# Queries of heads 2 to 7 of an expert stage as one fp32 product, without hi/lo splits of their weights

**Profiler page.** How to read it: one execution, slowest core, us unless ns; L and a number is a source line. 1 busy time by engine, 2 the same in 40 slices (tenths; PEclk the granted TensorE clock), 3 DMA queues, 4 the chain that set the end, 5 groups by cost and what they waited for, 6 DMA issues and landing times.

```text
span 4011.2 us, 40608 instructions
## 1 busy us (share of the span) xinstructions
PE 3028.1 (75%) x14588; PEld 2242.0 (56%) x14588; DVE 2637.7 (66%) x4567; ACT 1227.7 (31%) x1807; POOL 1049.0 (26%) x1133
## 2 busy tenths in 40 slices
PE   8999999989999899999999953443437973433335
PEld 7897888958887588888786641111113661111111
DVE  5655666656665566664664587778784577778776
ACT  4444444334443344444442321111102231111110
POOL 2000000000000000000000066666663046666665
PEclk9999999999999999999999976676768986767668
DMA  6624555434554356552555289999998279999998
GB/s 208 211 109 142 189 192 187 167 110 158 194 180 147 107 163 203 172 201 74 172 188 183 90 320 359 364 356 354 360 385 297 78 269 362 349 359 363 367 364 330
DMA packets 411557, 940.72 MB, mean 235 GB/s; under 512 B 24656, under 2 KB 207472, under 8 KB 411392
## 3 DMA queue, kind: packets, MB, share of 16 engines
q0 software_dynamic: 150800, 547.19, 36.3%
q1 hardware_dynamic: 259744, 390.09, 28.9%
q10 hardware_dynamic: 848, 1.31, 0.1%
HBM read 937.45 MB, written 1.05 MB: 234 GB/s over the span
## 4 chain that ended last, share of the span: by engine, by line
PE 58%; DVE 26%; issue 5%; another core or an unknown queue 4%; POOL 3%; DMA 2%; ACT 1%; DVEq 0%; SPq 0%; POOLq 0%; ACTq 0%
PE pair L872 16%; DVE wide_ring L2289 10%; PE pair L874 8%; DVE pair L2329 6%; PE pair L680 6%; PE pair L682 6%; PE pair L681 6%; PE pair L774 4%; PE pair L751 4%; DVE deep_ring L2289 3%; POOL wide_ring L2461 2%; PE pair L759 1%; PE pair L810 1%; DMA wide_ring<-in_ffn_w_gate_up 1%
## 5 line engine op out<-in xcount | busy, mean ns | idle before, releaser
L872 PE MATMUL pair<-x_both,wide_hi 128*128 128x512 f32 x2752 | 973.9, 398 | 0.4
L1255 PE MATMUL pair<-wide_ring,arena 128*128 128x512 f32 x816 | 446.4, 696 | 678.1 <-issue 478.5
L1614 DVE TENSOR_TENSOR wide_lo<-wide_ring,wide_hi 128x2048 fp32r<-128x2048 f32 x228 | 521.8, 2289 | 490.2 <-ACT wide_hi L1334 485.1
L874 PE MATMUL pair<-x_both,wide_lo 128*128 128x256 f32 x2752 | 772.1, 281 | 0.0
L1255 PEld LDWEIGHTS pair<-wide_ring,arena 128*128 128x128 f32 x816 | 171.9, 222 | 948.6 <-issue 868.8
L2440 POOL TENSOR_TENSOR small<-small,minus_half 128x1 f32<-128x1 f32 (+2 forms) x42 | 28.3, 673 | 2404.5 <-DVE small L1736 2138.4
L872 PEld LDWEIGHTS pair<-x_both,wide_hi 128*128 128x128 f32 x2752 | 517.0, 188 | 130.0 <-issue 4.2
L1334 ACT ACTIVATE wide_hi<-wide_ring 128x2048 fp32r<-128x2048 f32 x228 | 435.9, 1912 | 487.4 <-DMA wide_ring<-in_ffn_w_gate_up 320.8
L874 PEld LDWEIGHTS pair<-x_both,wide_lo 128*128 128x128 f32 x2752 | 519.7, 189 | 2.3
L2289 DVE CUSTOM_DVE_ANT_0 wide_ring<-wide_ring,pair 128x1024 f32<-128x1024 f32 x408 | 491.3, 1210 | 27.2 <-issue 25.7
L2461 POOL DMA_INDIRECT wide_ring<-in_peer_v,pk_idx x408 | 394.2, 966 | 244.2 <-issue 107.3
(11 more groups left out here) (337 smaller groups left out, 5251.9 us busy)
## 6 DMA issues: line engine op xcount, KB each, us to landing
wide_ring<-in_ffn_w_gate_up SPq DMA_DIRECT2D x176, 1024.0 KB, 9.6
deep_ring<-in_ffn_w_down SPq DMA_DIRECT2D x88, 1024.0 KB, 5.0
wide_ring<-in_sb_w_qkv SPq DMA_DIRECT2D x12, 2048.0 KB, 12.4
wide_ring<-in_w_in SPq DMA_DIRECT2D x12, 2048.0 KB, 9.6
wide_ring<-in_peer_w_q SPq DMA_DIRECT2D x8, 2048.0 KB, 13.9
wide_ring<-in_moba_w_qkv SPq DMA_DIRECT2D x6, 2048.0 KB, 13.0
deep_ring<-in_sb_w_o SPq DMA_DIRECT2D x8, 1024.0 KB, 7.5
deep_ring<-in_w_out SPq DMA_DIRECT2D x8, 1024.0 KB, 7.5
```

Source lines behind the costliest of these rows:

```text
L872: mm(o[:, 0:2 * TOK], hi, x_both[:, k].rearrange("p a t -> p (a t)"), start=k == 0, stop=k == KT - 1, skip_group_check=True)
L874: ins = mm(o[:, 0:TOK], lo, x_hi[:, k], start=False, stop=k == KT - 1, skip_group_check=True)
L1255: ins = mm(acc[t][h][:, :], pk_diag[:, s % 2, k], row_at(ph, row)[:, h * 512:(h + 1) * 512], start=first, stop=last, skip_group_check=True)
L1614: V.tensor_tensor(wide_lo[:, split_at(ph, j)], half_panel(ph, wide_ring[:, slot], j), wide_hi[:, split_at(ph, j)].bitcast(F32), ALU.subtra ...
```

**Old kernel.**

- median time of three runs: 4008.57 us (4008.26 to 4012.03)
- the profiled execution's own time: 4012.94 us
- its span: 4011.2 us
- TensorE matmul / weight load busy: 75% / 56% of the span
- VectorE busy: 66%
- ScalarE busy: 31%
- GpSimd busy: 26%
- all DMA queues: 940.72 MB, mean 235 GB/s
- `L1614` VectorE, all low parts of wide weights: 228 of 2289 ns mean
- `L1334` ScalarE, all high parts of wide weights: 228 of 1912 ns mean

**Computes.**

```python
def peer(xn, w_q, keys1, keys2, u, v):
    q = (xt @ w_q).reshape(T, PEER_HEADS, 2, PEER_HALF)        # 8 heads, 2 x 128
    s1 = jnp.einsum('thd,nd->thn', q[:, :, 0], keys1)
    s2 = jnp.einsum('thd,nd->thn', q[:, :, 1], keys2)
    v1, i1 = lax.top_k(s1, PEER_TOPK)                          # 16 of 128
    v2, i2 = lax.top_k(s2, PEER_TOPK)
    cand = (v1[..., :, None] + v2[..., None, :]).reshape(T, PEER_HEADS, PEER_TOPK * PEER_TOPK)
    sc, ci = lax.top_k(cand, PEER_TOPK)                        # 16 experts of 16384
    ...
    ub = jnp.take(u, eb, axis=0)                               # one row of 1024 per pick
    hb = jax.nn.gelu(jnp.einsum('tkd,td->tk', ub, xb), approximate=False)
    vb = jnp.take(v, eb, axis=0)
    return jnp.einsum('tk,tkd->td', gb * hb, vb)
```

**Change tried.** Heads 0 and 1 keep their splits. For heads 2 to 7 no high or low parts are made. VectorE writes the normed input once as fp32 (`xT`, the sum of its two parts), and TensorE multiplies it in fp32 with the weights as loaded. Heads 2 and 3 are read from their panel in the ring; ScalarE copies the weights of heads 4 to 7 into a free part of `arena` (`pk_query`), and their two panels are released to the rows by those copies. The order in which the rows take the panels' slots becomes 0, 2, 3, 1.

```diff
+ROW_PANELS = (0, 2, 3, 1)
-    "peer": dict(wide_hi=8, wide_lo=8, wide=8, wide_read=8, resid=4),
+    "peer": dict(wide_hi=2, wide_lo=2, wide=8, wide_read=8, resid=4),
+        pk_query = cut(6144, 2, 2, KT * 2 * P).rearrange("p a b (k m n) -> p a b k m n", k=KT, m=2)
...
-            panel = (ph.at["wide"] // 2 + (slot - DEEPROWS) // 4) % GSLOTS
+            panel = (ph.at["wide"] // 2 + ROW_PANELS[(slot - DEEPROWS) // 4]) % GSLOTS
...
# TensorE, queries(h)
-                    pe.wait_ge(S["wide_lo"], at["wide_lo"] + h + 1)
+                    if h < 2:
+                        pe.wait_ge(S["wide_lo"], at["wide_lo"] + h + 1)
+                    elif h < 4:
+                        await_wide(ph, 1)
+                        pe.wait_ge(S["x_whole"], i + 1)
+                        panel = half_panel(ph, wide_ring[:, (at["wide"] // 2 + 1) % GSLOTS], j)
+                    else:
+                        pe.wait_ge(S["q_kept"], 4 * i + h - 3)
+                        panel = kept_query(ph, h)
...
                         for c in range(KT):
+                            if h >= 2:
+                                ins = mm(work[j][:, m * TOK:(m + 1) * TOK], panel[:, c, m], xT[:, c],
+                                         start=c == 0, stop=c == KT - 1)
+                                continue
...
                 queries(0)
                 key_scores(0)
                 queries(1)
-                for h in range(2, PK_HEADS):
+                key_scores(1)
+                queries(2)
+                for h in range(3, PK_HEADS):
                     queries(h)
                     key_scores(h - 1)
# ScalarE
+                def keep_query(h):
+
+                    g = at["wide"] // 2 + h // 2
+                    act.wait_ge(wide_in[g % GSLOTS], 16 * wide_dmas[g])
+                    act.wait_ge(S["wide"], at["wide"] + h // 2 - 1)
+                    A_(kept_query(ph, h), half_panel(ph, wide_ring[:, g % GSLOTS], h % 2),
+                       ACT.Copy).then_inc(S["q_kept"], 1)
...
-                copy_q(0)
-                copy_scores(0)
-                next_split(0)
-                for h in range(1, PK_HEADS):
-                    next_split(h)
+                for h in range(2):
                     copy_q(h)
-                    if h > 1:
-                        copy_scores(h - 1)
-                    if h in (1, 4):
-                        gates(h // 4)
+                    copy_scores(h)
+                    keep_query(4 + 2 * h)
+                    keep_query(5 + 2 * h)
+                gates(0)
+                copy_q(2)
+                gates(1)
+                for h in range(3, PK_HEADS):
+                    copy_q(h)
+                    copy_scores(h - 1)
                 copy_scores(PK_HEADS - 1)
# VectorE
-                split_head(1)
-                pick(0, 0, 4)
-                split_head(2)
-                pick(0, 4, PICK_STAGES)
-                split_head(3)
-                split_head(4)
-                pick(1, 0, 7)
-                split_head(5)
-                pick(1, 7, PICK_STAGES)
-                split_head(6)
+                wide_half(ph, 0, 1)
...
+                V.tensor_tensor(xT[:], x_hi.bitcast(F32), x_lo.bitcast(F32),
+                                ALU.add).then_inc(S["x_whole"], 1)
+                pick(0, 0, PICK_STAGES)
+                pick(1, 0, PICK_STAGES)
                 for s in range(STEPS):
                     for n in range(BURST):
-                        if s == 0 and n == 3:
-                            split_head(7)
                         dot(s, n)
# GpSimd, what the first 20 rows wait for
-                    elif k < ROWSLOTS:
+                    elif k < DEEPROWS + 4:
 
-                        pool.wait_ge(S["wide_lo"], ph.at["wide_lo"] + 2 * ((k - DEEPROWS) // 4 + 1))
+                        pool.wait_ge(S["wide_lo"], ph.at["wide_lo"] + 2)
+                    elif k < ROWSLOTS - 4:
+
+                        pool.wait_ge(S["q_kept"], 4 * i + 2 * ((k - DEEPROWS) // 4))
+                    elif k < ROWSLOTS:
+
+                        pool.wait_ge(S["wide"], ph.at["wide"] + 4)
```

More of the change, by code:

```diff
@@ L398, in build @@
             "xn_copied",
+            "x_whole",
+            "q_kept",
             "row_used",
@@ L466, in ds, with kept_query @@
             return bass.ds(at, n)
+        def kept_query(ph, h):
+            return pk_query[:, h % 2, split_at(ph, h // 2 - 2)]
         def row_at(ph, k):
@@ L1548, in product_keys @@
                 A_(pair[1][:], xn[:, 0], ACT.Copy).then_inc(S["xn_copied"], 1)
-                def next_split(h):
-                    if h + 2 < PK_HEADS:
-                        wide_half(ph, (h + 2) // 2, h % 2)
                 def copy_q(h):
@@ L2275, in product_keys @@
                 row_sum = pair[3]
-                def split_head(h):
-                    wide_half(ph, h // 2, h % 2)
                 def pick(s, first, last):
@@ L2349, in add_mixed @@
                         V.tensor_tensor(r, acc[t][h][:, :], r, ALU.add).then_inc(S["resid"], 1)
-                split_head(1)
-                pick(0, 0, 4)
-                split_head(2)
-                pick(0, 4, PICK_STAGES)
-                split_head(3)
-                split_head(4)
-                pick(1, 0, 7)
-                split_head(5)
-                pick(1, 7, PICK_STAGES)
-                split_head(6)
+                wide_half(ph, 0, 1)
+                normed = phases[ph.n - 1].at
+                dve.wait_ge(S["moved_even"], normed["moved_even"] + 2)
+                dve.wait_ge(S["moved_odd"], normed["moved_odd"] + 2)
+                V.tensor_tensor(xT[:], x_hi.bitcast(F32), x_lo.bitcast(F32),
+                                ALU.add).then_inc(S["x_whole"], 1)
+                pick(0, 0, PICK_STAGES)
+                pick(1, 0, PICK_STAGES)
                 for s in range(STEPS):
                     for n in range(BURST):
-                        if s == 0 and n == 3:
-                            split_head(7)
                         dot(s, n)
```

**Effect.** New time over old: 1.0050, so close to no change.

The changed kernel took 4029.18 us (median of 8 runs, 4022.04 to 4034.02) against 4007.62 us (8 runs): a ratio of 1.0050, with a 95% interval of 1.0039 to 1.0061. It is slower by some 20 us where 14.6 us less were forecast. The profiled execution took 4028.12 us (span 4026.4 us); the one before took 4012.94 us (span 4011.2 us). Three of the 27 executions behind the last two experiments ran at a lower granted clock and took over 4950 us, and no ratio uses them.

The account below looks back on a forecast made before the run. Gathers bound each expert stage: 7.7 us idle DMA time filled plus 2.3 us earlier start less about 2.3 us gives 7.7 us. Two stages give 15 us, 14.6 kept: 3994 us, range 3987 to 4002 us.

Parts of the forecast that it names:

- the gathers bound a stage: In a running expert stage, DMA engines are busy 0.96 of the time at 364 GB/s, VectorE 392 of 500 us.
- 7.7 us of unused DMA time: In a stage's first 25 us of gathers, 252 GB/s move 6.3 MB, which would take 17.3 us at 364 GB/s.
- the 2.3 us that the sum took off: Per-stage deduction of about 2.3 us until the first bytes flow and for what the DMA engines never fill.
- splits on VectorE stretch GpSimd's issues: At a stage's start, GpSimd's first issues take 2.84 and 1.99 us beside VectorE's splits, against 0.94 undisturbed.
- The first gather 2.3 us earlier: Removing a 2.27 us split from the picks of step 0 lets GpSimd's first issue come 2.3 us earlier.
- The first dot product some 10 us earlier: VectorE's first dot product, at 2326.85 us before, can come some 10 us earlier, so buffers aren't released late.
- The sum of 7.7 us a stage: Gain per expert stage: 7.7 us idle DMA time filled, plus 2.3 us earlier start, less about 2.3 us.
- lie beside this: TensorE's fp32 products and ScalarE's four copies, about 1.9 us each, aren't needed before step 0's dot products.
- The strongest way to slower: Products and copies delay scores of heads 1, 2 and the last panel: 5 us a stage net, 4019 us; slower's chance 0.03.

Follow-up runs that it names:

- the last two experiments: The kernel before with at most four gathers under way in each stage's first 64 rows: 4013.81 us, ratio 1.0017; the changed kernel unaltered, run again: 4024.06 us, ratio 1.0046.

**Why the prediction was wrong.**

The main cause of the 20 us: the change moved TensorE's work on the queries into the stretch in which the gathers fill the DMA engines, where TensorE nearly stands still (the stops, below), and ScalarE does the gelu of step 0 (the first of the stage's 16 steps) only behind the copies of all eight heads. So VectorE waited 19.5 us for that gelu in the first expert stage, its buffers stayed taken, and GpSimd issued no gather for 19.3 us in the first stage and 20.1 us in the second. Each half of this was taken away by itself. With the gelu of step 0 and the gates of step 2 put ahead of the copies of heads 5 to 7, the changed kernel took 0.9974 of the time before, where the change stands at 1.0050. With at most four gathers under way TensorE had no stops, and it took 0.9991.

Point by point:

- That the gathers bound a stage and that their start had 7.7 us of unused DMA time was right. Without the splits the first 25 us moved 352 GB/s instead of 252, which is 2.5 MB more, or 6.9 us at the 364 GB/s of the long middle. So 0.8 us of the 7.7 stayed unused; the 2.3 us that the sum took off for this and for the time until the first bytes flow had no measurement behind them.
- That splits on VectorE stretch GpSimd's issues was right: the first two took 1.06 and 0.96 us instead of 2.84 and 1.99. The Trainium skill, SBUF — State Buffer, Who interferes with whom, says that a `tensor_tensor` with both inputs in SBUF contends with GpSimd's reads; the trace agrees, with splits of that kind beside issues that read their indices.
- The first gather 2.3 us earlier: 2.1 us measured, counted from the entry into the stage, which came 2.7 us later. The first dot product some 10 us earlier: 9.6 us, or 12.4 us counted from the entry.
- The sum of 7.7 us a stage came near the measured gain where its condition held: with only a quarter of the queries' products for heads 2 to 7 the kernel took 15.8 us less than before, against the 14.6 us forecast. With all products and only the gelu and gates moved ahead it took 10.0 us less.
- The step that failed is that the fp32 products and ScalarE's copies "lie beside this: heads 2 to 7 aren't needed before the dot products of step 0". The picks need the last of them later, but the gelu of step 0 stands behind their copies in ScalarE's program, and VectorE's coefficients of step 0, in the midst of the dot products of step 1, stand behind the gelu with all that follows them. The prediction put no duration on the product either. It is 7.0 us a head, 1.2 us more than before, and head 2 ends 2.8 us later, counted from the stage's entry. With no stops at all the last scores were copied 44.8 us after the first gather, in the kernel with four gathers under way. That was all but early enough: VectorE waited 3.2 us for the gelu there.
- What wasn't foreseen is the stops. TensorE started one matmul every 1.4 to 2.8 us while 400 to 409 GB/s moved, and its signals arrived up to 22 us late. The kernel before met the same from 2343 us on: eight key scores took it 10 us, and the copy of head 7 came 19 us after the recorded end of its product. But no queries were left, and the dot products of step 0 ended at 2364.5 us, when the last scores were copied (2364.59). The limit of four gathers gave 1.0017 on the kernel before, so it is no gain by itself. It is the meeting of the full DMA system and the queries that costs.
- The strongest way to slower named the scores of heads 1 and 2 and the last panel, with some 5 us a stage net and 4019 us. Some of these were late: VectorE waited 5.1 us for the scores of head 2, and GpSimd 3.4 us for the slots of the last panel. But with the gelu moved ahead both waits were still there (5.1 and 3.4 us), and the kernel took 0.9974 of the time of the one without the change. The loss came from the last heads, so that 4019 us lies nearer to the result is luck.
- Whether three fp32r products instead of the fp32 one would help stays open: for heads 4 to 7 (without the low part of their weights) they gave 1.0043, within the interval of the change. Open too is what in the chip holds the engines back, and whether it goes by the rate of the gathers or by how many wait. In both stops (2320 to 2332 and 2344 to 2368 us) the DMA queues show no packet of the instruction queues, only gathers; that neither shows nor excludes a late instruction.

**What to carry to other kernels.**

Before work is called off the critical path, look for what stands behind it in the program of each engine that it passes through: a copy that nobody waits for still delays the next instruction of its engine. If a change makes gathers start sooner, list what else is still unfinished at that moment, as it now runs beside a full DMA system. Here the splits delayed the gathers, and so the queries were done before the DMA engines filled up: what looks like pure waste may be what keeps two bursts apart.

**What the hardware showed that wasn't expected.**

- While the gathers moved 400 to 409 GB/s, TensorE's weight loads and matmuls mostly started 0.7 us or a multiple of it apart, where they follow at 0.22 us at 319 to 325 GB/s. ScalarE saw its signals 11 and 22 us after the recorded end of the matmul, and GpSimd 12 us. The Trainium skill, Perfetto Trace Analysis, Tensor Engine Instruction, says that TensorE's end times are estimated, from the size of the instruction and an SBUF delay; so part of this delay may lie in the matmuls, and no run here splits it.
- TensorE isn't the only engine held up. VectorE waited 3.3 us in the changed kernel, 3.5 us in the kernel before and 7.5 us with a quarter of the products for a pick stage that depends only on its own stage before. With at most four gathers under way it had no such wait of over 0.4 us in the first 60 us of either stage, in the changed kernel and in the one before.
- The stop doesn't begin with the clock. TensorE goes idle at 2324.3 us, and the record of the granted clock falls from 1.00 (2.4 GHz) to 0.50 (1.2 GHz) only at 2326.6 us. From 2318 to 2323 us the clock is 1.00 and from 2328 to 2333 us 0.50. With at most four gathers under way it stays at 1.00 throughout the queries.
- One fp32 product of 256 columns is two matmuls of 0.22 us in the trace, 0.44 us, more than the three fp32r products of 0.12 us that it replaces.
- GpSimd issued every 1.24 us, 0.52 MB each or some 421 GB/s, and the DMA engines moved 400 to 409 GB/s in these stretches: the gathers come only 3 to 5% faster than they are served. By the packets never more than 3.5 gathers were issued and not yet moved in the first 40 us of the stage, against 2.6 with the limit, so a small difference in load goes with the stops.
